# Mixing over tokens in plain fp32: values as one tile scaled by the root in place, mixing weights loaded and cut in the value stage

### What does this kernel compute?

```python
def sgu_mixer(h, w_in, v_gain, w_s, b_s, w_out):
    z = jax.nn.gelu(h @ w_in, approximate=False)
    u, v = jnp.split(z, 2, axis=-1)                       # 2048 channels each
    v = rms_norm(v, v_gain).reshape(B, nc, CHUNK, SGU_GROUPS, SGU_GROUP_DIM)
    w_causal = jnp.tril(w_s)
    s = jnp.einsum('gts,bcsgd->bctgd', w_causal, v) + b_s.T[:, :, None]
    return (u * s.reshape(B, S, SGU_WIDTH)) @ w_out
```

### Which lines change?

The values stay one fp32 tile `v_all`: VectorE copies them out of PSUM, and ScalarE later scales them in place by their root (`root_values`), in iterations 1 to 4 of the gate stage. The mixing weights and biases of all groups come in four loads each on the queue of SyncE, behind the chunks 8, 11, 14 and 17 of the stream, and GpSimd cuts them to the causal part in place, in the value stage. `spatial` is then one plain fp32 matmul for each of three token tiles instead of two `F32R` ones, with three banks in turn, and `mix` is one operation instead of two. Group 0 is mixed in iteration 3, groups 1 to 6 two at a time in iterations 4 to 6, and each later group in its own iteration. On ScalarE an iteration is now: copy of the half sum, split of the next chunk, gelu of this iteration, root, gate copies. The host packs `ws_t` and `b_s` for the four loads.

```diff
@@ -78,6 +78,9 @@
 WS_WIDE = WS_0 + WIN
 WS_PARTS = ((0, 0, WS_0), (1, LEAD, WS_1), (2, WIN - 4, WS_2))
 LATE = 4
+MIX_AFTER = (8, 11, 14, 17)
+MIX_TURNS = [[], [], [], [0], [1, 2], [3, 4], [5, 6]] + [[g] for g in range(7, GROUPS)]
+MIX_BANKS = (4, 5, 6)
 OUT_BANKS, DN_BANKS = (1, 6, 7), (6, 7, 4)
 PAIR_BANKS = (2, 4, 0)
 
@@ -174,18 +177,15 @@
 
 
         gate_mem = ExitStack()
-        v_h = sb("v_h", [P, 3, GROUPS * P], F32R, gate_mem)
-        v_l = sb("v_l", [P, 3, GROUPS * P], F32R, gate_mem)
+        v_all = sb("v_all", [P, 3, GROUPS * P], F32, gate_mem)
         sg_v = sb("sg_v", [P, 2, XW], F32, gate_mem)
         sg_g = sb("sg_g", [P, 2, XW], F32, gate_mem)
-        junk = sb("junk", [P, 512], F32, gate_mem)
         v_sq = sb("v_sq", [P, 3, 4], F32, gate_mem)
-        ring_w = sb("ring_w", [P, 4, WS_COLS], F32, gate_mem)
-        ring_b = sb("ring_b", [P, 4, WIN], F32, gate_mem)
+        mix_w = sb("mix_w", [P, GROUPS, WS_WIDE], F32, gate_mem)
+        mix_b = sb("mix_b", [P, GROUPS, WIN], F32, gate_mem)
         causal = sb("causal", [P, WS_COLS], F32, gate_mem)
-        w_r = sb("w_r", [P, 2, WS_COLS], F32, gate_mem)
         sg_a = sb("sg_a", [P, 2, WIN], F32, gate_mem)
-        sg_u = sb("sg_u", [P, 2, WIN], F32, gate_mem)
+        sg_u = sb("sg_u", [P, 4, WIN], F32, gate_mem)
         sg_t = sb("sg_t", [P, 2, WIN], F32, gate_mem)
         sg_s = sb("sg_s", [P, 3, WIN], F32, gate_mem)
         rel_sb = sb("rel_sb", [BUCKETS, HEADS], F32, gate_mem)
@@ -220,14 +220,11 @@
         valid_sb = sb("valid_sb", [P, 1])
 
 
-        sq_last = ring_w[:, 0:KT - POOL_TILES, 0:XW]
+        sq_last = mix_w[:, 0:KT - POOL_TILES, 0:XW]
 
         act_h, act_l = act_s[:, :, 0, :], act_s[:, :, 1, :]
-        wr_at = GROUPS * 2 * WIN
         hn_h, hn_l = hn_s[:, :, 0, :], hn_s[:, :, 1, :]
-        wr = act_s[:].rearrange("p k z n -> p (k z n)")[:, wr_at:wr_at + 4 * WS_WIDE]\
-            .rearrange("p (z r n) -> p z r n", z=2, r=2)
-        wr_h, wr_l = wr[:, 0], wr[:, 1]
...
@@ -411,6 +404,14 @@
             sp.dma_start(rowp[:], rows.partition_broadcast(P)).then_inc(rows_landed, 16)
             for c in range(2, CHUNKS):
                 load(c)
+                if c in MIX_AFTER:
+
+                    i = MIX_AFTER.index(c)
+                    four = slice(4 * i, 4 * i + 4)
+                    if i == 0:
+                        sp.wait_ge(mean_ready, 1)
+                    sp.dma_start(mix_w[:, four, 0:WS_COLS], ws_t[i]).then_inc(ws_landed[i], 16)
+                    sp.dma_start(mix_b[:, four, :], b_s[i]).then_inc(b_landed[i], 16)
             for j in range(2):
 
                 sp.wait_ge(added, j + 1)
@@ -464,21 +465,20 @@
                 part = causal[:, at:at + width]
                 pool.affine_select(out=part, in_=part, compare_op=ALU.is_ge, fill=0.0, base=first,
                                    pattern=[[1, width]], channel_multiplier=-1).then_inc(causal_cut, 1)
-            pool.memset(wr[:, :, :, WS_COLS:].bitcast(F32), 0.0).then_inc(wr_padded, 1)
+            pool.memset(mix_w[:, :, WS_COLS:], 0.0).then_inc(mix_padded, 1)
+            pool.wait_ge(causal_cut, 3)
+            for g in range(GROUPS):
+                pool.wait_ge(ws_landed[g // 4], 16)
+                w = mix_w[:, g, 0:WS_COLS]
+                pool.tensor_tensor(w, w, causal[:], ALU.mult).then_inc(mix_cut, 1)
             pool.wait_ge(vmean_ready, 1)
             pool.tensor_tensor(r_v[:, 0:3], v_mean[:, 1, 0:3], half_neg[:, 0:3], ALU.pow).then_inc(rv_ready, 1)
-            pool.wait_ge(rv_ready, 1)
-            pool.wait_ge(causal_cut, 3)
-            for t, at, width in ((0, WS_0, P), (1, WS_1, WIN - LEAD), (2, WS_2, 4)):
-                part = causal[:, at:at + width]
-                pool.tensor_scalar(part, part, r_v[:, t:t + 1], 1.0, ALU.mult, ALU.mult).then_inc(causal_scaled, 1)
-            pool.wait_ge(causal_scaled, 3)
 
             def gate(g):
 
                 pool.wait_ge(mix_added, g + 1)
                 pool.wait_ge(u_gelu, g + 1)
-                pool.tensor_tensor(sg_s[:, g % 3, :], sg_s[:, g % 3, :], sg_u[:, g % 2, :], ALU.mult)\
+                pool.tensor_tensor(sg_s[:, g % 3, :], sg_s[:, g % 3, :], sg_u[:, g % 4, :], ALU.mult)\
                     .then_inc(gated, 1)
 
             def gate_lo(g):
@@ -487,18 +487,10 @@
                     .then_inc(gated_lo, 1)
 
             for g in range(GROUPS):
-                pool.wait_ge(ws_landed[g % 4], 16 * (g // 4 + 1))
-                if g >= 2:
-                    pool.wait_ge(wr_lo, g - 1)
-                pool.tensor_tensor(w_r[:, g % 2, :], ring_w[:, g % 4, :], causal[:], ALU.mult).then_inc(wr_scaled, 1)
-                if g >= 2:
-                    gate(g - 2)
-                if g >= 3:
-                    gate_lo(g - 3)
-            for g in range(GROUPS, GROUPS + 3):
-                if g - 2 < GROUPS:
-                    gate(g - 2)
-                gate_lo(g - 3)
+                gate(g)
+                if g >= 1:
+                    gate_lo(g - 1)
+            gate_lo(GROUPS - 1)
             stats(1, win)
             root(1)
 
@@ -592,15 +584,6 @@
                 cols_ = slice(0, XW) if n == 0 else win
                 act.activation(hn_h[:, d, cols_], h[:, d, cols_], ACT.Copy, scale=gain(at + d)).then_inc(hn_hi, 1)
 
-            def fetch(g):
-                if g >= 4:
-
-                    act.wait_ge(wr_scaled, g - 3)
-                    act.wait_ge(mixed, g - 3)
-                act.dma_start(ring_w[:, g % 4, :], ws_t[g]).then_inc(ws_landed[g % 4], 16)
-                act.dma_start(ring_b[:, g % 4, :], b_s[g].partition_broadcast(P)).then_inc(b_landed[g % 4], 16)
-
-
             act.wait_ge(consts_ready, 1)
             act.activation(half_neg[:], ones[:, 0:HEADS], ACT.Copy, scale=-0.5).then_inc(powers_ready, 1)
             advance(1 - AHEAD)
@@ -613,17 +596,20 @@
             advance(0)
 
 
-            def values_hi(j):
+            def square_values(j):
                 act.wait_ge(v_turned, 4 * j + 4)
+                if j >= 1:
+                    act.wait_ge(v_squared, 3 * j)
                 for t in range(3):
-                    b = 3 * j + t
-                    if b >= 1:
-                        act.wait_ge(v_squared, b)
-                    act.activation(junk[:], ps[:, TURNED_BANKS[j % 2][t], :], ACT.Square, accum_out=v_sq[:, t, j:j + 1])\
-                        .then_inc(v_squared, 1)
+                    act.activation(junk[:, t, :], ps[:, TURNED_BANKS[j % 2][t], :], ACT.Square,
+                                   accum_out=v_sq[:, t, j:j + 1]).then_inc(v_squared, 1)
+
+            def root_values(j):
+                act.wait_ge(v_placed, 3 * j + 3)
+                act.wait_ge(rv_ready, 1)
                 for t in range(3):
-                    act.activation(v_h[:, t, j * 512:(j + 1) * 512], ps[:, TURNED_BANKS[j % 2][t], :], ACT.Copy)\
-                        .then_inc(v_hi, 1)
+                    part = v_all[:, t, j * 512:(j + 1) * 512]
+                    act.activation(part, part, ACT.Copy, scale=r_v[:, t:t + 1]).then_inc(v_rooted, 1)
 
             for g in range(GROUPS):
                 advance(C_V + g + 1)
...
@@ -631,15 +617,13 @@
                 if g >= 2:
                     act.wait_ge(v_turned, g - 1)
                 act.activation(sg_g[:, g % 2, :], sg_v[:, g % 2, :], ACT.Gelu).then_inc(v_gelu, 1)
-                if g % 4 == 2 and g > 2:
-                    values_hi(g // 4 - 1)
-                if g in (3, 4, 7, 8):
-                    fetch((3, 4, 7, 8).index(g))
+                if g % 4 == 1 and g > 1:
+                    square_values(g // 4 - 1)
                 if g == 9:
                     act.wait_ge(lines_ready, 1)
                     act.dma_start(lines, line_sb[:].unsqueeze(1).broadcast_to([HEADS, NQ, LINE]))\
                         .then_inc(lines_stored, 16)
-            values_hi(GROUPS // 4 - 1)
+            square_values(GROUPS // 4 - 1)
 
             def gate_hi(g):
                 act.wait_ge(gated, g + 1)
@@ -647,31 +631,25 @@
 
             def gelu(g):
                 act.wait_ge(u_scaled, g + 1)
-                if g >= 2:
-                    act.wait_ge(gated, g - 1)
-                act.activation(sg_u[:, g % 2, :], sg_a[:, g % 2, :], ACT.Gelu).then_inc(u_gelu, 1)
+                if g >= 4:
+                    act.wait_ge(gated, g - 3)
+                act.activation(sg_u[:, g % 4, :], sg_a[:, g % 2, :], ACT.Gelu).then_inc(u_gelu, 1)
 
             for g in range(GROUPS):
-                advance(C_U + g + 1)
-                act.wait_ge(wr_scaled, g + 1)
-                if g >= 2:
-                    act.wait_ge(mix_full, g - 1)
-                act.activation(wr_h[:, g % 2, 0:WS_COLS], w_r[:, g % 2, :], ACT.Copy).then_inc(wr_hi, 1)
-
                 act.wait_ge(chunk_used, C_U + g + 1)
                 if g >= 2:
                     act.wait_ge(main_free, G_U + g - 1)
```

(115 more changed lines are left out.)

### What does the profiler show before the change?

How to read it: one execution, slowest core, us unless ns; L and a number is a source line. 1 busy time by engine, 2 the same in 40 slices (tenths; PEclk the granted TensorE clock), 3 DMA queues, 4 the chain that set the end, 5 groups by cost and what they waited for, 6 DMA issues and landing times. The chain is left out here.

```text
span 514.0 us, 7985 instructions; the slowest of 8 cores (512.4 to 514.0 us)
## 1 busy us (share of the span) xinstructions
PE 463.7 (90%) x2788; PEld 392.8 (76%) x2788; DVE 417.1 (81%) x671; ACT 324.9 (63%) x569; POOL 222.4 (43%) x219
## 2 busy tenths in 40 slices
PE   2999998998899999999999949999739899999995
PEld 1899988887899999999999949986427455455563
DVE  3765548999767799999999985687886986888983
ACT  4566666565535678877777613455664786777861
POOL 5500006888622204546456751123300045777790
PEclk9899999999899999999999969999857999999998
DMA  7995885988289997777676644777314899999990
GB/s 187 270 240 163 219 229 148 209 205 223 87 232 332 279 280 240 227 228 213 208 213 210 231 137 152 216 231 212 120 42 125 244 271 325 332 325 309 328 317 25
DMA packets 37387, 112.90 MB, mean 220 GB/s; under 512 B 3993, under 2 KB 11593, under 8 KB 37347
## 3 DMA queue, kind: packets, MB, share of 16 engines
q1 hardware_dynamic: 30384, 106.53, 68.0%
q10 hardware_dynamic: 6835, 5.80, 5.8%
q0 software_dynamic: 128, 0.05, 0.1%
HBM read 110.92 MB, written 1.45 MB: 219 GB/s over the span
## 5 line engine op out<-in xcount | busy, mean ns | idle before, releaser
L845 DVE TENSOR_TENSOR w_l<-raw_a,w_h 128x1024 fp32r<-128x1024 f32 x129 | 158.0, 1242 | 27.5 <-ACT w_h L585 27.4
L585 ACT ACTIVATE w_h<-raw_a 128x1024 fp32r<-128x1024 f32 x129 | 132.8, 1050 | 19.7 <-DMA raw_a<-stream 12.7
L1260 PE MATMUL ps<-hn_s,w_h 128*128 128x392 f32 x480 | 142.6, 366 | 0.3
L1261 PE MATMUL ps<-hn_s,w_l 128*128 128x196 f32 x480 | 121.1, 252 | 0.0
L1260 PE MATMUL ps<-act_s,w_h 128*128 128x392 f32 x304 | 93.5, 377 | 7.2 <-DVE h L888 6.5
L1261 PEld LDWEIGHTS ps<-hn_s,w_l 128*128 128x128 f32 x480 | 91.7, 191 | 0.0
L1260 PEld LDWEIGHTS ps<-hn_s,w_h 128*128 128x128 f32 x480 | 90.2, 188 | 1.5 <-issue 1.1
L845 DVE TENSOR_TENSOR w_l<-raw_b,w_h 128x1024 fp32r<-128x1024 f32 x60 | 79.9, 1356 | 13.8 <-ACT w_h L585 13.8
L1261 PE MATMUL ps<-act_s,w_l 128*128 128x196 f32 x304 | 78.6, 259 | 0.0
L1260 PEld LDWEIGHTS ps<-act_s,w_h 128*128 128x128 f32 x304 | 59.5, 196 | 8.3 <-DVE h L888 6.7
L585 ACT ACTIVATE w_h<-raw_b 128x1024 fp32r<-128x1024 f32 x60 | 61.0, 1047 | 4.4 <-PE ps L1331 3.3
(11 more groups left out here) (185 smaller groups left out, 854.8 us busy)
## 6 DMA issues: line engine op xcount, KB each, us to landing
raw_a<-stream SPq DMA_DIRECT2D x136, 512.0 KB, 6.4
raw_b<-stream SPq DMA_DIRECT2D x64, 512.0 KB, 6.6
ring_w<-ws_t ACTq DMA_DIRECT2D x16, 132.0 KB, 4.6
ring_b<-b_s ACTq DMA_DIRECT2D x16, 98.0 KB, 5.3
rel_lines<-line_sb ACTq DMA_DIRECT2D x1, 1138.5 KB, 17.3
h<-x_t SPq DMA_DIRECT2D x8, 130.0 KB, 7.7
bias<-rel_lines ACTq DMA_DIRECT2D x1, 845.2 KB
out<-h SPq DMA_DIRECT2D x2, 138.0 KB
```

The lines of the kernel that those rows point to most:

```text
L585: act.activation(halves(c)[0], raw(c), ACT.Copy).then_inc(hi_split, 1)
L845: dve.tensor_tensor(halves(c)[1], raw(c), halves(c)[0].bitcast(F32), ALU.subtract)\
L1260: pe.matmul(both, stat_h, mov, start=start, stop=False)
L1261: return pe.matmul(both[:, 0], stat_l, mov_h, start=False, stop=stop)
```

### How long did it take before?

| | us |
|---|---|
| median of 3 runs | 516.79 (516.45 to 517.35) |
| profiled execution | 515.78 |
| its span | 514.0 (cores 512.4 to 514.0) |
| TensorE busy | 463.7 (90%) |
| VectorE busy | 417.1 (81%) |
| ScalarE busy | 324.9 (63%) |
| GpSimd busy | 222.4 (43%) |

### What did the forecast say?

The prediction took a ScalarE-VectorE loop to bound the gate iterations: last copy at 77 + 15 x 3.75 + 6.6 = 139.9 us instead of 132.2, with 6 of the 7 us staying, so 523 us, range 515.5 to 528.

### Faster or slower?

New time over old: 1.0114, so slower.

The changed kernel takes 522.57 us (median, 521.57 to 523.33) and the kernel before 516.62 us (516.31 to 517.35) in the same comparison. The ratio is 1.0114, with a 95% interval of 1.0099 to 1.0129. The forecast was 523.

The account below looks back on a forecast made before the run.

Parts of the forecast that it names:

- VectorE limits before and is relieved, but the relief doesn't count: Gate iterations: VectorE limits them at 3.38 us; its own work falls to about 2.6, but the order becomes a loop.
- TensorE pays a little more for plain fp32, but has room: Gate iterations: plain fp32 costs TensorE a little more, which its gaps have room for; no size given.
- The loop through both engines costs 3.75 us per iteration, summed from durations before: Gate iterations: ScalarE and VectorE durations in turn sum to 4.07 us, less about 0.3 for overlap, so 3.75.
- The root scaling lies in series, 6.6 us in all: Gate iterations 1 to 4: twelve 512-wide ScalarE passes in the same loop, some 0.55 us each after overlap, 6.6 us.
- The loop starts at 77 us: Gate stage start: last transposes begin at 74.4 us, three squares bring the loop's start to about 77, not 81.5.
- The last copy comes at 139.9 us: End of the gate iterations: 77 + 15 x 3.75 + 6.6 = 139.9 us instead of 132.2.
- Most of the shift of 7 us stays; 6 in the total: After the gate stage: projection starts on iteration 14, the rest is TensorE-bound, so 6 of the 7 us stay.
- The loads in the value stage are hidden: Value stage: the extra loads are counted as hidden, with no time added.
- The case for a faster kernel: Gate iterations: loop costs less than its durations say, 3.1 us per iteration, 511 us; faster by over 0.2% given 0.17.

### Why was the prediction right?

The main cause of the slowdown is the order of the operations, not their cost. In each of the 16 iterations of the changed kernel's gate stage ScalarE makes the high half of the next weights (a rounded copy), and then waits for the gelu input of the same iteration, which VectorE makes only after subtracting that high half. With the high half made one iteration earlier, and nothing else changed, the kernel took 506 us instead of 522.57, 2% less than the kernel before (516.6). With the same coupling put into the kernel before (ScalarE takes the gelu of this iteration and not of the one before), and nothing else changed, it took 533.5 us. In the loop lie also the passes that scale the values by their root: with them left out, and the loop kept, the first four cores took 513.3 instead of 519.6 us (median), as much as in the kernel before (513.5).

Point by point:

- *VectorE limits before and is relieved, but the relief doesn't count.* Right. VectorE's busy time fell by 19 us, and the gate loop still took 65.0 us for 15 steps instead of 50.7. The saving turned into waits of the two engines for each other, 28.1 and 26.0 us between 80 and 140 us. VectorE's own work, put at 2.6 us per iteration, was about 2.2. The sum itself was off: 3.38 us less the two operations taken off, 0.84 and 0.41, leaves 2.1. The forecast time doesn't use this number.
- *TensorE pays a little more for plain fp32, but has room.* It didn't pay: the matmuls that mix one group took 0.72 us from their start to the start of the next matmul; before, it was 0.77. The room was there; TensorE stood for 6.39 us before the output projection.
- *The loop through both engines costs 3.75 us per iteration, summed from durations before.* Right: from gelu to gelu it was 3.75 us in the plain iterations. GpSimd worked while VectorE waited, as was assumed, so VectorE's multiplication took 0.36 us, not the 0.87 it mostly took before.
- *The root scaling lies in series, 6.6 us in all.* Right, and in the total partly by luck. Three of the four iterations took 5.33 us and the last 5.59; with the scaling left out they took 3.68 and 3.93, and the first four cores were 6.3 us faster. Above 3.75 us that adds up to the 6.6 us, because three of these iterations lack the gate copy that the 3.75 contains. The passes alone take about 1.84 us per iteration and not 1.65, because one 512-column pass takes 0.71 us and not the 0.63 interpolated.
- *The loop starts at 77 us.* Missed: it started at 74.1. The last turn of the values (a transpose on TensorE) came at 72.1 us instead of 74.4. Before, TensorE waited 1.16 us for the last gelu of the value stage, which began at 73.69: its input stood on VectorE behind the low halves of the third quarter of the values, and these waited for six passes on ScalarE (67.67 to 71.25 us). In the changed kernel ScalarE makes only three passes over that quarter, an iteration earlier (63.48 to 65.19 us), the last gelu began at 69.57, and TensorE did not wait for it. The start of the loop was taken from a row of the kernel before that the change itself moved.
- *Not in the sum: iterations that mix two groups, and the first one.* Put at nothing. Three iterations with two mixings took 4.0 to 4.24 us, and the first, in which VectorE still places the last values, 4.42. Together they add 1.9 us to fifteen times 3.75.
- *The last copy comes at 139.9 us.* It came at 139.1. The early start (2.9 us) and the longer loop (2.1 us) nearly cancel, so this number was better than its parts: that is luck.
- *Most of the shift of 7 us stays; 6 in the total.* It did: the output projection began 7.6 us later, the span grew by 6.5 and the median time by 5.95 us. From the first up-projection to the end the slowest cores took 336.3 us, against 337.1 before, with the same work. That is within the spread of the cores: 333.6 to 336.9 us after, 335.0 to 337.1 before. No run shows a cause for the step from 7 to 6.
- *The loads in the value stage are hidden.* Right: TensorE was busy for all of 25 to 60 us with DMA engines up to 99% busy, and the kernel with the high half one iteration earlier, which has the same loads at the same places, was faster than the kernel before.

The case for a faster kernel was an iteration of 3.1 us on the relieved VectorE and 511 us. That rate is real: the kernel with the high half one iteration earlier reached it, but bound by TensorE, which was busy for all of 100 to 140 us. What stood between the change and that gain was how far ahead ScalarE makes its high half.

### What carries over to other kernels?

Before moving or merging operations on several engines that run in order, follow one item around the lists: if engine A waits for B's result of this iteration, and B waits for A's of this iteration, the period is the sum of both parts and not the larger of them. Relieving one engine doesn't help there; letting one of the two hand-offs run an iteration ahead does. In a profile such a loop shows as two engines, each far from full, at the top of the waits with each other's names and one wait per iteration.

### What did the runs show of the hardware?

- The same VectorE operations took very different times, in step with what GpSimd did beside them. The 128x264 subtraction took 0.84 us (median) in the kernel before, where GpSimd was busy 85% of the time between 100 and 120 us, and 0.42 us in the same kernel with ScalarE's gelu moved into the iteration of its input, where the two worked mostly in turn. The 128x196 multiplication took 0.87 and 0.35 us. In the changed kernel GpSimd's own gate product took 0.61 us alone and 1.59 us beside VectorE's 1024-column subtraction, itself stretched from 1.23 to 1.43 us. In the kernel before, such a subtraction beside a product of 1.52 us took 1.21 us, so not both sides are stretched each time. The Trainium skill, in "SBUF — State Buffer", section "Who interferes with whom", says that a VectorE instruction with two SBUF inputs contends with a GpSimd instruction that reads SBUF; these numbers agree.
- A wait cost TensorE more than its length here. After it stood for 6.39 us, its granted clock in the changed kernel was 0.56 of full between 140 and 144 us, which is near its lower level of 1.2 GHz, and a 392-column matmul took 0.58 us instead of 0.36. In the kernel with the high half one iteration earlier, which had no gap there, the clock was 1.00 from 100 to 148 us. The kernel before has such a dip too (0.57 between 132 and 136 us), after a wait of 2.69 us, so this does not separate it from the changed one, but it is part of what the reordering gives back.
